# A hybrid decoder layer on eight cores: norm squares added in fours or eights, score jobs in pairs, ring blocks asked for earlier, smaller last tiles and a new order

## The chip, the cores and the metric

The kernel is one program for all eight cores of a Trainium2 chip (two dies of four cores). Each pair of cores takes one of the four sequences of the batch. The metric is the time on the device of the slowest core, in microseconds. A core has five engines: TensorE (PE, matmuls), ScalarE (ACT, activations), VectorE (DVE, elementwise work), GpSimd (POOL, here only the issuer of weight loads) and SyncE (SP, the issuer of all other transfers).

## The reference

One layer with model width 1024, for 4 sequences of 4096 tokens:

```
h = x + 1/2 * SwiGLU_1(RMSNorm(h))                 # hidden width 2816
z = RMSNorm(h) @ W_in -> c_q | c_kv | k_rope | z_pool
a = causal latent attention, 4 heads of 128 + 64 rotary columns
p = causal pooling over windows 2, 4, 8, 16, then a matmul per group
h = h + concat(a, p) @ W_out
h = h + CrossAttn(RMSNorm(h), RMSNorm(mem))        # 4 heads, 256 memory tokens
h = h + 1/2 * SwiGLU_2(RMSNorm(h))
out = RMSNorm(h)
```

All of it is float32 in the reference; the kernel multiplies in bfloat16 and accumulates in float32.

## The kernel before

**Two programs.** Even cores run the first part of a sequence (tiles of 512, 512, 512, 512, 256 and 304 tokens), odd cores the last (keys and values of all eight tiles of 512, and all other work for the last 464 + 512 + 512). Activations lie channels by tokens: eight chunks of 128 channels, each as wide as the tile. Both programs live in one kernel (`Variant`, `late` False or True); a branch on the core's number picks one.

**Steps.** An FFN is cut into hidden blocks of 128 (`f`), and these into four passes of 5, 5, 6 and 6. A step is one pass for some tiles (`STEPS`). For each block and tile PE does eight matmuls for the gate and eight for the up part (line 1078), ACT and DVE form the product, and after a pass the down matmuls (line 1089, eight outputs `m` of 5 or 6 matmuls) are added into the tile by DVE (line 1448). Weights for gate and up (`d_wgu`, 512 KB, five buffers and a few more late in the program) and for down (`d_wd`, 160 or 192 KB, three and later seven buffers) are loaded by POOL's queue, which turns float32 into bfloat16. A down block serves all tiles of its step.

**Norms.** For each of eight chunks ACT squares (line 1272), PE multiplies the squares by a matrix of ones and so sums over partitions into one PSUM bank (line 1069), ACT takes the logarithm and the exponential of it, and DVE applies the factor chunk by chunk (line 1411). Before, DVE added the squares of two chunks ahead of the matmul (line 1418) for the norms that are not in the list `single`; the others had a matmul for each chunk. The squares have three buffers.

**Attention.** A score job (line 1181) makes the scores of two heads against one block of 128 keys: two matmuls with 128 rows of keys and two with 64 rows (the rotary part), which use different halves of the array. ACT takes exponentials (line 1360), PE multiplies by the values (line 1191), DVE keeps the sums of the softmax in float32 (line 1580), and a float32 matmul with ones adds them over partitions at the end (line 1199). If a score job follows another directly, it begins with the 64-row matmuls (`rope_first`); after that the next one begins with the 128-row matmuls again.

**Ring.** The projections in and out and the two matmuls of cross attention (lines 1142, 1211, 1219, 1233) take their weights in blocks of 256 KB from a ring of four buffers that SP fills from HBM. `feed` asks for the next blocks as soon as one is taken: at most `deep` of them are loaded ahead.

**Order.** Nothing is scheduled at run time. When the kernel is built, `Plan` runs all jobs as streams against a rough model of costs: at each turn the job that could start first is placed, ties go to the lower priority number (`p_...` in the table `ORDER`), and banks are given by rank (`norm`, `unit`, `sc`, ...). Each engine then runs its list in that order and waits on semaphores. So a change of a cost, a rank or a priority moves instructions everywhere. `groups` says how many hidden blocks of a step are done for one tile before the next tile.

**Start and end.** SP asks for the constants, tile 0 in four parts and tile 1 in two, POOL for the first gate/up block; the next four blocks wait for parts of tile 0 (`first_gate`). At the end each tile gets its final norm and goes out in four transfers of two chunks.

## Time and profile before

| what | before |
|---|---|
| median of 3 runs | 1776.43 us |
| lowest and highest | 1775.67 and 1896.41 us |
| the profiled execution | 1780.42 us |
| its span on core 0, the slowest | 1778.9 us |
| slowest odd core (core 3) | 1764.6 us |
| PE busy on core 0 | 1715.1 us |

The span runs from the first to the last instruction of the slowest core; the execution's time is 1.5 us longer. In the rows below, an operation is named by its line in the kernel, its engine and what it writes and reads; `ps` is PSUM, `arena` the one large SBUF buffer. "Idle before" is the time in which the engine stood still just ahead of such an instruction, followed by what ended most of it. Matmuls are pipelined: the rate of the stream is read from the distance between starts, not from the duration of one. A row of windows gives the stretch, its length, the busy us of PE, PE's weight loads, DVE, ACT and POOL (with counts), the granted clock, the DMA share and GB/s. A few matmul records are missing, which is why a count can be 7 where eight were run.

### The profile page before, as it was taken

What the parts mean: (1) busy time and instruction counts of PE and PEld (TensorE: products, weight loads), DVE (VectorE), ACT (ScalarE), POOL (GpSimd) and SP (SyncE); (2) the same over time, 40 slices, a digit from 0 to 9 for tenths busy, and PEclk for the clock granted to TensorE, in tenths of its full rate; (3) what the DMA queues carried; (4) which work ended last, traced back from release to release, by engine and by line L of the source; (5) the groups of instructions that cost most, each with busy time, mean ns of one, the idle gap of its engine ahead of it and who ended that gap; (6) DMA issues with size and microseconds to landing.
All of it is one profiled execution on the core that took longest, in us unless ns stands there. A gap on an engine that the chain in (4) does not pass through costs nothing.

```text
span 1778.9 us, 31666 instructions; the slowest of 8 cores (1755.2 to 1778.9 us)
## 1 busy us (share of the span) xinstructions
PE 1715.1 (96%) x9310; PEld 899.4 (51%) x9483; DVE 1052.4 (59%) x2013; ACT 802.8 (45%) x1658; POOL 168.0 (9%) x321
## 2 busy tenths in 40 slices
PE   5999999999999999999999999999999998999996
PEld 2444454445455455445554445445555565555454
DVE  3574513257767576575576866466767754544456
ACT  4623232154626444454545562545636544433344
POOL 1011211000000000000010001000001120111110
PEclk9999999999999999999999999999999999999998
DMA  9499977633344334414543236443546666565554
GB/s 212 77 166 176 166 153 132 168 62 62 82 100 99 97 62 106 119 23 97 126 75 80 42 70 125 100 77 71 119 101 129 138 119 150 79 101 94 86 83 153
DMA packets 102429, 190.24 MB, mean 107 GB/s; under 512 B 26544, under 2 KB 48560, under 8 KB 101360
## 3 DMA queue, kind: packets, MB, share of 16 engines
q0 software_dynamic: 45584, 100.22, 37.1%
q1 hardware_dynamic: 56672, 87.89, 16.3%
q8 instruction: 86, 1.41, 0.3%
q14 instruction: 87, 0.71, 0.1%
HBM read 266.28 MB, written 21.74 MB: 162 GB/s over the span
## 4 chain that ended last, share of the span: by engine, by line
PE 90%; DMA 6%; issue 1%; DVE 1%; ACT 1%; POOL 0%; SPq 0%; DVEq 0%; ACTq 0%; POOLq 0%
PE ps L1078 42%; PE ps L1089 21%; PE ps L1181 5%; PE ps L1233 4%; PE ps L1219 4%; PE ps L1142 4%; PE ps L1211 3%; PE ps L1191 3%; PE ps L1069 2%; DMA arena<-w_out 1%; PE ps L1199 1%; DMA arena<-x 1%; DMA arena<-w_mkv 1%; DMA arena<-win_s 1%; DMA arena<-vo_s 1%
## 5 line engine op out<-in xcount | busy, mean ns | idle before, releaser
L1078 PE MATMUL ps<-arena 128*128 128x512 bf16 (+2 forms) x4149 | 809.0, 347 | 8.1 <-DVE arena L1411 2.6
L1078 PEld LDWEIGHTS ps<-arena 128*128 128x128 bf16 x4224 | 411.0, 98 | 366.8 <-issue 17.4
L1089 PE MATMUL ps<-arena 128*128 128x512 bf16 (+2 forms) x2058 | 413.0, 346 | 5.7 <-DMA arena<-w_out 1.2
L1448 DVE SCALAR_TENSOR_TENSOR arena<-ps,arena 128x512 f32<-128x512 f32 (+2 forms) x384 | 228.8, 608 | 158.7 <-PE ps L1089 154.7
L1089 PEld LDWEIGHTS ps<-arena 128*128 128x128 bf16 x2112 | 202.5, 98 | 178.6 <-issue 10.2
L1433 DVE TENSOR_TENSOR arena<-ps,arena 128x512 bf16<-128x512 f32 (+2 forms) x264 | 160.2, 608 | 133.6 <-PE ps L1078 114.4
L1422 DVE TENSOR_TENSOR arena<-ps,arena 128x512 f32<-128x512 f32 (+2 forms) x213 | 125.1, 588 | 174.7 <-ACT arena L1294 174.2
L1360 ACT ACTIVATE arena<-ps 128x512 bf16<-128x512 f32 (+6 forms) x316 | 131.2, 464 | 173.3 <-PE ps L1181 147.2
L1286 ACT ACTIVATE arena<-ps 128x512 f32<-128x512 f32 (+2 forms) x213 | 110.0, 517 | 188.7 <-PE ps L1078 166.4
L1272 ACT ACTIVATE arena<-arena 128x512 f32<-128x512 f32 (+5 forms) x248 | 129.7, 553 | 126.0 <-DVE arena L1418 79.2
L1411 DVE SCALAR_TENSOR_TENSOR arena<-arena 128x512 bf16<-128x512 f32 (+5 forms) x248 | 151.0, 658 | 32.6 <-ACT arena L1282 32.3
L1620 POOL DMA_DIRECT2D arena<-wgu x109 | 57.6, 528 | 928.8 <-PE ps L1078 885.1
L1294 ACT ACTIVATE arena<-arena 128x512 f32<-128x512 f32 (+2 forms) x213 | 116.8, 548 | 16.2 <-ACT arena L1290 1.1
L1290 ACT ACTIVATE arena<-arena 128x512 f32<-128x512 f32 (+2 forms) x213 | 117.2, 550 | 14.7 <-ACT arena L1286 0.4
L1580 DVE TENSOR_TENSOR arena<-arena 128x512 f32<-128x512 f32 (+5 forms) x268 | 123.6, 505 | 0.3 <-DVE arena L1580 0.2
L1181 PE MATMUL ps<-arena 128*128 128x512 bf16 (+11 forms) x627 | 109.6, 316 | 0.4 <-issue 0.2
L1219 PE MATMUL ps<-arena 128*128 128x512 bf16 (+2 forms) x380 | 76.0, 351 | 5.1 <-DMA arena<-xk_s 4.9
L1069 PE MATMUL ps<-arena 128*128 128x512 bf16 (+2 forms) x192 | 61.6, 352 | 20.0 <-ACT arena L1272 19.5
L1181 PEld LDWEIGHTS ps<-arena 64*128 64x128 bf16 (+2 forms) x632 | 43.0, 95 | 73.2 <-issue 47.0
L1233 PE MATMUL ps<-arena 128*128 128x512 bf16 (+2 forms) x379 | 74.3, 352 | 4.6 <-DMA arena<-vo_s 4.3
L1142 PE MATMUL ps<-arena 128*128 128x512 bf16 (+2 forms) x378 | 74.8, 346 | 2.2 <-DMA arena<-win_s 1.7
L1298 ACT ACTIVATE arena<-ps 128x512 bf16<-128x512 f32 x51 | 30.8, 604 | 99.7 <-PE ps L1078 99.7
(101 smaller groups left out, 1117.8 us busy)
## 6 DMA issues: line engine op xcount, KB each, us to landing
arena<-wgu POOLq DMA_DIRECT2D x110, 512.0 KB, 6.0
arena<-wdb POOLq DMA_DIRECT2D x80, 192.0 KB, 3.7
arena<-wda POOLq DMA_DIRECT2D x80, 160.0 KB, 3.7
arena<-win_s SPq DMA_DIRECT2D x48, 256.0 KB, 3.2
arena<-wo_s SPq DMA_DIRECT2D x48, 256.0 KB, 3.4
arena<-xk_s SPq DMA_DIRECT2D x48, 256.0 KB, 3.2
arena<-vo_s SPq DMA_DIRECT2D x48, 256.0 KB, 3.4
outT<-arena SPq DMA_DIRECT2D x16, 512.0 KB, 3.4
```

The lines of the kernel that those rows point to most:

```text
L1078: ins = e.matmul(ps[:, b, 0:self.fw(which, t)], lhsT=wt[:, 0 if kind == "gate" else 1, kc, :], rhs=self.ffn_in(which, t, kc), start=kc == ...
L1089: ins = e.matmul(ps[:, b, 0:N], lhsT=wt[:, (f - f0) * 128:(f - f0 + 1) * 128], rhs=self.product(si, f, t), start=f == f0, stop=f == f1 - 1)
L1142: ins = e.matmul(ps[:, b, 0:N], lhsT=wt[:, kc * 128:(kc + 1) * 128], rhs=self.UN[:, kc, part], start=kc == 0, stop=kc == 7)
L1181: ins = e.matmul(ps[0:kw, b[h], n0:n1], lhsT=self.KR[pr, ks] if rope else self.KVN[:, ks], rhs=self.QPE[pr, p, n0:n1] if rope else self.QA ...
L1219: ins = e.matmul(ps[:, b, 0:self.wq[t]], lhsT=wt[:, kc * 128:(kc + 1) * 128], rhs=self.HN[:, kc, 0:self.wq[t]], start=kc == 0, stop=kc == 7)
L1233: ins = e.matmul(ps[:, b, 0:self.wq[t]], lhsT=wt[:, kk * 128:(kk + 1) * 128], rhs=self.PX[:, kk, 0:self.wq[t]], start=kk == 0, stop=kk == 7)
L1272: e.activation(out=sq[j.slot][:, 0:N], in_=src, func=AF.Square).then_inc(S["sq"], 1)
L1360: e.activation(out=self.PT[j.slot][0:kw, n0:n1], in_=ps[0:kw, b, n0:n1], func=AF.Exp, scale=float(192.0 ** -0.5)).then_inc(S["ex"], 1)
L1411: e.scalar_tensor_tensor(out=dst, in0=src, scalar=SC[:, col:col + 1], in1=self.RSTD[j.slot][:, 0:N], op0=ALU.mult, op1=ALU.mult).then_inc( ...
L1422: e.tensor_tensor(out=self.EX[j.slot][:, 0:N], in0=ps[:, b, 0:N], in1=self.EX[j.slot][:, 0:N], op=ALU.mult).then_inc(S["m1"], 1)
L1433: e.tensor_tensor(out=self.product(si, f, t), in0=ps[:, b, 0:N], in1=silu[:, 0:N], op=ALU.mult).then_inc(S["prod"], 1)
L1448: e.scalar_tensor_tensor(out=h, in0=ps[:, b, 0:self.fw(which, t)], scalar=0.5, in1=h, op0=ALU.mult, op1=ALU.add).then_inc(S["dadd"], 1)
```

## The change

- Norms: the list `single` becomes a table `added` with one, two, four or eight per norm (2 where it has no entry, at most 2 for the query norm, 1 for the key/value and memory norms). With four or eight, DVE adds chunk after chunk into the first buffer in float32 and writes bfloat16 with the last add; PE then has one matmul for four or eight chunks.
- Score jobs: with `stick` (1 on even cores, 0 on odd ones) the planner places a following score job at once if it could start by then. Its model now knows which job of a pair is the cheaper one.
- Ring: `deep` 1 becomes 2 (even) and 3 (odd).
- Head: SP asks for the constants and tile 0 only; POOL waits for the second part of tile 0 and then asks for three gate/up blocks; tile 1 follows the first of these. A small activation loads ACT's table early.
- Last pieces: the even program's tile of 304 becomes pieces of 176 and 128 in the last step, the odd one's second half of 256 becomes 128 and 128. In the last step the down weights are loaded once for each of three groups of tiles.
- The planner's costs are new, it knows that a chain of matmuls can start before its last input (`lead`), and all ranks, priorities and groups are new.
- The float32 sums of the softmax stay as they are.

```diff
+E5 = FIRST[5][1]
+PIECES = {False: {6: (5, 0, E5 - 128), 7: (5, E5 - 128, E5)}, True: {8: (7, 0, 256), 9: (7, 256, 384), 10: (7, 384, 512)}}
+LAST_DOWNS = {False: ((4,), (6,), (7,)), True: ((8,), (9,), (10,))}
+HEAD = 3
...
     def run(self):
...
             self.put(j)
+            if self.stick and j.kind == "sc":
+                s.head = next(s.gen)
+                if s.head is not None and s.head.kind == "sc" and (self.start(s.head) or 1e9) < self.free["pe"] + 0.05:
+                    j, s.head = s.head, None
+                    self.put(j)
...
+    def added(self, n):
+
+        if n[0] in ("kvn", "mem"):
+            return 1
+        most = self.k["added"].get(n, 2)
+        return min(most, 2) if n[0] == "qn" else most
...
-            if pairs:
-                self.sq_lock.put(0)
-                yield Job("dve", "sqa", n + (c,), 0.15 + 0.54 * w, [("sq",) + n + (c - 1,), got], slot=(first, sl))
-                got = ("sqa",) + n + (c,)
+            if many > 1:
+                if c % many == 0:
+                    first, before = sl, got
+                    continue
+                yield Job("dve", "sqa", n + (c,), 0.064 + 0.54 * w, [before, got], slot=(first, sl))
+                got = before = ("sqa",) + n + (c,)
                 self.sq_slots.put(sl, got)
+                if c % many != many - 1:
+                    continue
+                sl = first
+                self.sq_lock.put(0)
...
-            for m in range(8):
+            for g, m in itertools.product(range(len(self.downs[si])), range(8)):
                 sl, freed = yield from self.wd_slots.get()
...
     def head_gpsimd(self, e, S):
-        e.dma_start(out=self.WGU[0], in_=self.dr["wgu"][0][0]).then_inc(S["d_wgu0"], 16)
+        e.wait_ge(S["d_h0_1"], 16)
+        for f in range(HEAD):
+            e.dma_start(out=self.WGU[f], in_=self.dr["wgu"][0][f]).then_inc(S["d_wgu%d" % f], 16)
```

Three places show what moves. First PE on the even cores, in the attention of the third tile (lines 1181 and 1209 are score jobs, 1191 and 1219 the matmuls with the values, 1078/1105 gate and up, 1089/1117 down; the first number is that of before). Before:

```order
L1089 MATMUL ps<-arena 128x512 x6
L1181 MATMUL ps<-arena 128x512 x4
L1089 MATMUL ps<-arena 128x256 x6
L1181 MATMUL ps<-arena 128x512 x4
L1191 MATMUL ps<-arena 128x512 x4
L1181 MATMUL ps<-arena 128x512 x8
```

Now:

```order
L1105 MATMUL ps<-arena 128x304 x16
L1209 MATMUL ps<-arena 128x512 x8
L1219 MATMUL ps<-arena 128x512 x4
L1105 MATMUL ps<-arena 128x304 x24
L1105 MATMUL ps<-arena 128x512 x16
L1209 MATMUL ps<-arena 128x512 x8
```

Single score jobs of four matmuls became runs of eight, two jobs side by side. Over the program, adjacent pairs go from 18 to 79.

Second PE on the odd cores, in the attention of their second own tile. Before:

```order
L1181 MATMUL ps<-arena 128x512 x8
L1166 MATMUL ps<-arena 128x512 x2
L1191 MATMUL ps<-arena 128x512 x4
L1089 MATMUL ps<-arena 128x464 x5
L1181 MATMUL ps<-arena 128x512 x8
L1191 MATMUL ps<-arena 128x512 x4
```

Now:

```order
L1209 MATMUL ps<-arena 128x512 x4
L1096 MATMUL ps<-arena 128x512
L1105 MATMUL ps<-arena 128x464 x8
L1209 MATMUL ps<-arena 128x512 x4
L1219 MATMUL ps<-arena 128x512 x4
L1209 MATMUL ps<-arena 128x512 x4
```

Here the pairs are broken up; over the program they go from 82 to 49.

Third the end of POOL's queue on the odd cores (wgu gate and up, wdb down weights of the last two passes). Before:

```order
L1620 DMA arena<-wgu 128x2048 x7
L1626 DMA arena<-wdb 128x768 x7
L1620 DMA arena<-wgu 128x2048
L1626 DMA arena<-wdb 128x768
L1620 DMA arena<-wgu 128x2048 x3
L1626 DMA arena<-wdb 128x768 x9
```

Now:

```order
L1657 DMA arena<-wdb 128x768 x7
L1651 DMA arena<-wgu 128x2048 x6
L1657 DMA arena<-wdb 128x768 x8
L1651 DMA arena<-wgu 128x2048 x5
L1657 DMA arena<-wdb 128x768 x25
```

The queue now ends in 25 loads of down weights, 16 of them loads of the same eight blocks for the second and third group.

## Rows read from the trace of the kernel before

**Rows 1.** The page, part 1: the span, then engine, busy us, share, instructions.

```profile
span 1778.9 us, 31666 instructions; the slowest of 8 cores (1755.2 to 1778.9 us)
...
PE 1715.1 (96%) x9310; PEld 899.4 (51%) x9483; DVE 1052.4 (59%) x2013; ACT 802.8 (45%) x1658; POOL 168.0 (9%) x321
```

**Rows 2.** The page, part 2: 40 equal slices, busy tenths of PE, DMA share in tenths.

```profile
PE   5999999999999999999999999999999998999996
...
DMA  9499977633344334414543236443546666565554
```

**Rows 3.** Cores: span and mean granted clock.

```profile
core 0: 1778.9 us, clock 0.994
...
core 3: 1764.6 us, clock 0.994
...
core 6: 1772.9 us, clock 0.994
```

**Rows 4.** Waits of PE, core 0: line, releaser, total us, times, longest.

```profile
PE ps L1069 <- ACT arena L1272: 19.5, 8, 12.0
PE ps L1219 <- DMA arena<-xk_s: 4.9, 2, 4.0
PE ps L1233 <- DMA arena<-vo_s: 4.3, 2, 2.5
...
PE ps L1142 <- DMA arena<-win_s: 1.7, 2, 1.3
...
PE ps L1211 <- DMA arena<-wo_s: 1.4, 2, 0.8
```

**Rows 5.** Chain of waits, core 1: start us, us, what.

```profile
316.07 48.35 PE ps L1078 x224
```

**Rows 6.** Groups by line, core 0: count, busy, mean ns, idle before and releaser.

```profile
L1272 ACT ACTIVATE arena<-arena 128x512 f32<-128x512 f32 (+5 forms) x248 | 129.7, 553 | 126.0 <-DVE arena L1418 79.2 <-PE ps L1069 26.8 <-DMA arena<-x 5.1
...
L1620 POOL DMA_DIRECT2D arena<-wgu x109 | 57.6, 528 | 928.8 <-PE ps L1078 885.1 <-DMA arena<-x 14.6 <-PE ps L1211 12.1
...
L1418 DVE TENSOR_TENSOR arena<-arena 128x512 bf16<-128x512 f32 (+2 forms) x64 | 41.0, 641 | 12.6 <-ACT arena L1272 12.3
```

**Rows 7.** Timeline of PE, core 0, attention: start us, us, line, form, count.

```profile
1040.91 1.67 PE L1181 MATMUL ps<-arena 128*128 128x512 bf16 x8
1042.41 1.03 PE L1191 MATMUL ps<-arena 128*128 128x512 bf16 x4
...
1045.00 0.92 PE L1181 MATMUL ps<-arena 128*128 128x512 bf16 x4
1045.85 1.90 PE L1078 MATMUL ps<-arena 128*128 128x512 bf16 x8
```

**Rows 8.** Chain of waits, core 0, 1440 to 1530 us; then page, part 6.

```profile
1478.61 7.19 DMA arena<-xk_s
...
1498.82 5.96 DMA arena<-vo_s
...
arena<-xk_s SPq DMA_DIRECT2D x48, 256.0 KB, 3.2
```

**Rows 9.** Window of core 0: us, busy by engine, clock, DMA share, GB/s.

```profile
100.00:200.00 100.00, 94.57 (x487) 47.51 (x496) 56.30 (x107) 26.58 (x49) 17.65 (x33) 1.00 0.97 172
```

**Rows 10.** Timeline of core 0, the end.

```profile
1756.82 2.59 PE L1089 MATMUL ps<-arena 128*128 128x256 bf16 x20
...
1763.80 2.99 ACT L1272 ACTIVATE arena<-arena 128x304 bf16<-128x304 f32 x8
1764.06 3.25 DVE L1411 SCALAR_TENSOR_TENSOR arena<-arena 128x256 f32<-128x256 f32 x8 [1.21 <-ACT arena L1282]
...
1768.54 3.65 DVE L1411 SCALAR_TENSOR_TENSOR arena<-arena 128x304 f32<-128x304 f32 x8 [1.22 <-ACT arena L1282]
```

**Rows 11.** Windows of core 3, the same columns, attention of the odd program.

```profile
1000.00:1200.00 200.00, 196.36 (x943) 89.95 (x942) 118.02 (x191) 88.03 (x159) 20.58 (x39) 0.99 0.55 108
1200.00:1400.00 200.00, 195.89 (x989) 82.45 (x986) 157.42 (x284) 122.63 (x239) 17.94 (x34) 1.00 0.44 78
```

More of the change, by code:

```diff
@@ L57 @@
 ORDER = {
-    False: dict(norm=1, ntail=2, unit=7, down=9, prep=9, proj=3, small=0, sc=9, pv=9, tail=2, out=7, xs=9, xo=3, xsum=8,
-              p_norms=5, p_chain=7, p_attn=5, p_in=7, p_fin=7, p_down=7, p_unit=9, p_prod=5, p_dadd=5,
-              p_keys=3, p_q=5, p_pool=8, p_exp=5, p_acc=6, p_tail=1, p_radd=8, p_xexp=3, four=0, early_out=4,
-              deep=1,
-              single=(('ffn1', 0), ('ffn1', 2), ('ffn1', 4), ('ffn2', 0), ('ffn2', 3), ('fin', 3), ('fin', 4), ('fin', 5), ('mix', 1), ('mix', 2), ('mix', 4), ('mix', 5), ('xat', 4), ('xat', 5)),
-              groups=(5, 1, 1, 2, 1, 2, 1, 1, 1, 3, 1, 2, 2, 1, 1, 2, 1, 2, 2, 3)),
@@ L70, with __init__ @@
 }
 class Job:
[L76 removed]
+    def __init__(self, eng, kind, key, cost, after, bank=None, slot=None, freed=(), src=None, sem=None, inc=1, table=None, size=0, near=None, lag=0.0, lead=()):
         self.eng, self.kind, self.key, self.cost, self.after = eng, kind, key, cost, tuple(after) + tuple(freed)
@@ L119, in put @@
             cost = j.cost
-            if j.kind == "sc" and self.order["pe"][-1].kind == "sc":
-                cost -= 0.2
+            if j.eng == "pe":
+                self.row = j.kind == "sc" and not self.row
+                if j.kind == "sc" and not self.row:
+                    cost -= 0.2
             self.free[j.eng] = t + cost
-            fin = t + cost + self.LAT[j.eng]
+            fin = t + cost + self.LATER.get(j.kind, self.LAT[j.eng])
         assert j.name not in self.fin, j.name
@@ L138, in soon @@
     def soon(self, *names):
-        while not all(n in self.fin and self.fin[n] <= self.free["pe"] + 1.0 for n in names):
+        while not all(n in self.fin and self.fin[n] <= self.free["pe"] + 2.0 for n in names):
             yield None
@@ L231, in __init__ @@
         self.k = ORDER[late]
+        self.downs = {si: (tiles,) for si, (_, tiles, _, _) in enumerate(self.steps)}
+        self.downs[len(self.steps) - 1] = LAST_DOWNS[late]
         self.xslot = {(w, t): i for w, t, i, _ in XSLOT[late]}
@@ L1266, in scalar @@
                 w.wait_ge(*D[n])
-            if kind == "sq":
+            if kind == "warm":
+                w.wait_ge(*D["ones",])
+                e.activation(out=self.TS16[:, 0:1], in_=self.ONES[:, 0:1], func=AF.Ln).then_inc(S["warm"], 1)
+            elif kind == "sq":
                 w.wait_ge(*D[j.src])
@@ L1417, in vector @@
                 one, two = j.slot
-                e.tensor_tensor(out=self.SQH[one][:, 0:N], in0=self.SQ[one][:, 0:N], in1=self.SQ[two][:, 0:N], op=ALU.add).then_inc(S["sqa"], 1)
+                done = k[-1] % many == many - 1
+                e.tensor_tensor(out=(self.SQH if done else self.SQ)[one][:, 0:N], in0=self.SQ[one][:, 0:N], in1=self.SQ[two][:, 0:N], op=ALU.add).then_inc(S["sqa"], 1)
             elif kind == "m1":
```

254 lines of the change are left out of this document (131 added, 123 removed).

## The prediction, made before the changed kernel was run

> **What bounds the kernel now.** I read the busy table first [rows 1]: TensorE (PE) is busy 1715.1 of 1778.9 us, VectorE (DVE) 1052.4, ScalarE 802.8. The slices [rows 2] say that this is no mean over different stages: PE is at nine tenths or more in all but the first slice, one late in the program (eight tenths) and the last. Its granted clock is 0.994 of 2.4 GHz in the mean [rows 3]. So the time is PE's own work plus two ends, and what a change is worth is what it takes out of PE's queue or out of the few places where PE stands still. Then the cores [rows 3]. The chip runs two programs: even cores (0, 2, 4, 6) take the first part of a sequence, odd ones the last. The slowest even core ends at 1778.9 us, the slowest odd one at 1764.6, so an edit must help both: if only the even program gets faster, the odd one sets the time from 14 us below on. Next the waits of PE on core 0 [rows 4]: 19.5 us for the squares of norms (12.0 of it once, before the first matmul), and 12.3 us in four rows for blocks of weights that the SP queue loads into the ring (xk_s, vo_s, win_s, wo_s). The rate of the stream comes from a stretch that nothing disturbs [rows 5]: 224 matmuls of 512 columns in 48.35 us, 0.216 us each.
>
> The sum is made against the profiled execution, 1780.4 us (span 1778.9 and 1.5 around it). The median of the runs is 1776.4, 4.0 lower.
>
> **The change, part by part.** *Norm sums.* Each norm squares eight chunks on ScalarE and sums them over partitions by a matmul with ones on PE. Before, one or two squares were added on DVE ahead of a matmul; now the table `added` says one, two, four or eight. Counted over the order, the even program goes from 202 such matmuls to 101. With their widths (512, 304, 256 and, in the new last pieces, 176 and 128 columns) that is 164.3 against 72.8 matmuls of 512 columns; 91.5 x 0.216 = **19.8 us** less PE work. The odd program goes from 170 to 82, 156.3 against 61.5 full ones: 94.8 x 0.216 = **20.5 us**. DVE gets the adds: 64 become 173 on the even cores, 91.5 more of full width at 0.641 us [rows 6], 59 us. DVE has 726 us to spare [rows 1], so I cost them at nothing; their cover is that PE has other matmuls between a norm's squares and its use. If that cover were gone they would cost what they last (a rival below). Every add also reads two SBUF tiles while GpSimd issues the weight loads. The rows show 0.528 us per issue on GpSimd [rows 6] beside a DVE that is busy 59% of the time, and nothing stretched to the length of an add. The Trainium skill ("SBUF — State Buffer", Who interferes with whom) says that a VectorE instruction with two SBUF inputs holds off a GpSimd instruction that reads SBUF; by it some issues would take up to an add longer, by the row none does, and the sum goes by the row.
>
> *Score jobs.* A score job is four matmuls, two of 128 rows and two of 64 rows that run side by side. When two jobs stand next to each other, the second begins with the 64-row pair that the first ended with. In the attention of core 0 [rows 7] two adjacent jobs go from 1040.91 to 1042.41, 1.50 us, while a single one takes from 1045.00 to 1045.85, 0.85 us: a pair saves 0.20 us. The even program had 18 pairs of its 158 jobs and now has 79: 61 x 0.20 = **12.2 us** less. In the odd program `stick` is 0 and the new order has 49 pairs where the old had 82 of 168: 33 x 0.20 = **6.6 us more**. Here the change works against itself, on the cores that are next in line to be the slowest.
>
> *Ring blocks.* `deep` goes from 1 to 2 (even) and to 3 (odd): one or two more blocks are asked for ahead. On the even cores the chain runs through loads of 7.19 us (xk_s) and 5.96 us (vo_s) [rows 8], while the median load lands in 3.2 us; these are the narrow last tiles, where a block's matmuls last under 1.1 us. One more block ahead covers about one such stretch, not the slow landings beside weight loads. The bounds are 0 and the 12.3 us of the four wait rows [rows 4]; I take **8 us**, nearer to the upper end because the two long chain pieces make up most of those waits. For the odd cores I take 1. The Trainium skill ("DMA: Bandwidth & Descriptors", Anatomy of one DMA) gives, for a DMA issued from GpSimd, a fixed 2.0 us plus bytes at 436 GB/s, by my estimate 2.6 us for such a block: with it the loads of [rows 8] would be less than half as long and the term about 4 us.
>
> *Head.* The first three gate/up weights are asked for once the second part of tile 0 has landed, tile 1 after the first weights. That could bring the first gate matmul forward by up to 5 us. But the DMA engines are the limit there: at nine tenths in the first slice [rows 2] and still at 0.97 with 172 GB/s from 100 to 200 us [rows 9], and no byte is saved. An earlier start is paid back in that stretch. I take 0, bounds -5 and +3 (tile 1 now comes later). The activation table is loaded earlier, under the same wait for x: 0.
>
> *Last pieces.* The even program's last tile (304 columns) is now 176 and 128, the odd one's 256 is 128 and 128. After the last down matmul (1759.4) core 0 still needs 19.5 us: 4.4 until the last norm starts its squares, 2.99 us of squares and 3.65 us of applying at 304 columns, then the output [rows 10]. At 128 columns I expect 1.3 and 1.6 us less for squares and applying (by the step of applying from 3.25 us at 256 columns to 3.65 at 304, scaled for the squares), 0.4 less between them and about 3 less ahead of them, since the piece before is smaller too: 6 us less (even). From 256 columns, on the odd cores, it is 4 us. Against it, every group loads the eight down weights again: 16 more loads of 192 KB, 3.1 MB. At the 172 GB/s of a full DMA system that is 18 us of transfer inside a stretch in which PE has 12 us of down matmuls (48 each of 256, 176 and 128 columns, 0.216 us scaled by width) and some 7 us of gates and ups left, and the outputs want the same engines. I set 6 us of new waiting on the even cores and 3 on the odd ones, bounds 0 and 12. Net **0** and **-1**. The clock may fall to 1.2 GHz earlier in this stretch; while loads pace PE that costs nothing.
>
> *The rest of the order.* All priorities are new. On the odd cores PE idles 3.6 and 4.1 us in the two windows from 1000 to 1400 us, in attention [rows 11]; a new order can remove this or not, bounds 0 and 7.7, I take **5**. On the even cores some loads stand closer to their use; as nearest rows, PE's other DMA waits are 0.4 to 2 us each, I add **2**, bounds 0 and 8. The float32 softmax sums are as before.
>
> **The sum.** Even: 1780.4 - 19.8 - 12.2 - 8 - 0 + 2 = 1742.4. Odd: 1764.6 + 1.5 - 20.5 + 6.6 - 1 - 1 - 5 = 1745.2. The odd program becomes the slowest, just. The profiled execution stood 4.0 over the median with a core 0 that was 6 us over the next even core [rows 3]; how much of this the odd cores share is not shown, so I take half of it off: **1743 us**, 0.981 of before.
>
> **Rivals.** (a) *More is gained*: the ring waits go wholly (12.3), the odd cores' attention stalls too (7.7), and the start is kept (5). Even 1733, odd 1737, less the 4 of the median: about 1734. For it: each of these stalls has its own row. Against: the full DMA system ahead of 200 us. (b) *Given back*: the odd program keeps only its PE work, 1766.1 - 13.9 = 1752, the narrower last piece gives 4 and the reloaded down weights take their upper bound of 12: 1760. For it: 33 pairs lost and 25 loads in a row at the end of its queue. (c) *Slower*: in-order DVE becomes the cover that fails. An add waits for ScalarE's square, and behind it stand the gate products that free PSUM banks. Before, 64 adds had 12.6 us of idle ahead of them, 0.2 us each, and ScalarE's squares waited 79.2 us for adds to give back their three buffers [rows 6]. If 109 more adds stood exposed with their wait and length, 109 x 0.2 + 59 = 81 us against some 42 gained: 1776 + 39 = 1815. It decides only where DVE is full; its share of the span is 59% and would be 64%, and PE waits 19.5 us on norms in all, most of it at the ends. (d) *It does not do what it says*: the pairs save nothing because the next instructions absorb it, even 1755: within 2% like the forecast.
>
> **Chances.** A difference of 2% (35 us, time 1741) is about what a measurement of this kernel tells from no change. Forecast with its near neighbourhood 0.45, (a) 0.28, (b) 0.18, (d) 0.06, (c) 0.03. The forecast stands only 2 us above the 2% line, so a part of it (0.14) falls with (a) on the faster side: faster 0.42, same 0.55, slower 0.03. The range takes in (a) and (b) and the ends of the tail and ring terms, 1726 to 1764, and leaves out (c).
>
> **What would show it.** PE's ones matmuls: about 101 with some 20 us less; score runs of eight in the even cores' attention; ring waits of PE on core 0 under 5 us; the slowest core an odd one, within some us of the even ones; DVE adds near 173 at 0.64 us and DVE under 70%; PE waiting for wdb in the last 30 us. I am wrong if the even cores stay above 1755 (ring or tail), if the odd ones gain under 10 us, or if PE waits on DVE in the middle of the span.

## The result, and the profile after

The changed kernel takes 1794.7 us (median; 1792.8 to 1794.9 in the runs that are compared), the kernel before beside it 1777.2. The ratio is 1.0098, 95% interval 1.0084 to 1.0112: slower, by half of what the 2% line asks, and 31 us above the upper end of the forecast range. Some executions of all these kernels have a die at a lower clock throughout: they are left out of every time and ratio below, and that die out of every mean over cores.

The page of the changed kernel, core 0: part 1 (busy us, share, instructions), then part 4, the chain that ended last by engine.

```profile
PE 1705.8 (95%) x9526; PEld 899.0 (50%) x9526; DVE 1106.4 (62%) x2150; ACT 800.5 (45%) x1685; POOL 176.3 (10%) x337
...
PE 82%; DMA 13%; issue 2%; DVE 1%; ACT 1%; POOL 0%; SPq 0%; DVEq 0%; ACTq 0%; POOLq 0%
```

The span is 1793.0. PE is busy 9.3 us less than in [rows 1], although some 32 us of its work were taken out, and it stands still for 87 us where it stood still for 64. DMA is 13% of the chain; before it was 6%. The cores (span, mean granted clock):

```profile
core 0: 1793.0 us, clock 0.984
core 1: 1777.7 us, clock 0.991
core 2: 1782.6 us, clock 0.988
core 3: 1766.6 us, clock 0.993
...
core 6: 1790.2 us, clock 0.984
```

Beside [rows 3], the even cores lost most and their clock fell by a hundredth. A busy PE at the lower of its two levels (1.2 GHz) counts as busy, so part of the loss hides inside the 1705.8. Added up over slices of 2 us (busy time times what the granted clock lacks of 1.00), the lower level took 15.7 us out of core 0's busy time; before it took 4.0. Of the 11.7 us more, 5.6 fall behind 1740 us. The trace of before also has 173 matmul records fewer than weight loads, so that its busy time reads somewhat low. PE's waits on core 0, whole span (line and releaser, us in all, times, longest):

```profile
PE ps L1096 <- DVE arena L1451: 24.8, 8, 16.4
PE ps L1117 <- DMA arena<-wdb: 10.6, 11, 2.2
PE ps L1170 <- DMA arena<-win_s: 8.3, 4, 3.3
PE ps L1105 <- DMA arena<-wgu: 8.2, 5, 3.6
PE ps L1144 <- DMA arena<-w_mkv: 5.0, 1, 5.0
...
PE ps L1117 <- DMA arena<-wda: 4.4, 4, 2.2
PE ps L1239 <- DMA arena<-wo_s: 3.9, 2, 3.3
```

L1096 is the ones matmul, L1105 gate/up, L1117 down, L1144 the memory's keys and values, L1170 the input projection, L1239 the output one. Of the first row 16.4 us stand ahead of the very first matmul, where it was 12.0: the squares of all eight chunks are now added before PE gets its one matmul. The two ring waits that the forecast wanted gone (xk_s 4.9, vo_s 4.3 in [rows 4]) are gone: 0.7 and 0.3. In their place stand waits for loads that had no row worth a term before. Windows of the changed kernel, core 0 (from:to, length, busy us of PE, PEld, DVE, ACT, POOL, granted clock, DMA share, GB/s):

```profile
80.00:330.00 250.00, 238.68 (x1189) 116.43 (x1187) 108.03 (x192) 67.91 (x144) 41.88 (x79) 0.99 0.87 169
330.00:600.00 270.00, 260.91 (x1383) 133.67 (x1382) 174.19 (x338) 119.41 (x238) 16.36 (x31) 0.99 0.37 76
600.00:1000.00 400.00, 395.03 (x2166) 203.29 (x2165) 273.62 (x511) 195.77 (x386) 23.67 (x45) 1.00 0.41 86
1000.00:1400.00 400.00, 393.17 (x2249) 204.90 (x2248) 279.74 (x580) 211.98 (x481) 28.59 (x55) 1.00 0.45 93
1400.00:1700.00 300.00, 297.68 (x1787) 171.26 (x1785) 170.63 (x331) 127.98 (x262) 44.65 (x85) 1.00 0.65 114
```

The kernel before, the first two of these windows:

```profile
80.00:330.00 250.00, 242.50 (x1204) 118.80 (x1226) 109.19 (x192) 72.52 (x149) 41.48 (x78) 1.00 0.90 165
330.00:600.00 270.00, 266.16 (x1407) 138.07 (x1434) 167.83 (x325) 122.12 (x243) 17.42 (x33) 1.00 0.41 86
```

PE lost 9 us more to standing still between 80 and 600 us, and two of those windows ran at 0.99. PE's waits for loads between 80 and 600 us add up to 19.4, 19.3, 15.5 and 17.8 us on cores 0, 2, 4 and 6, before to 7.8, 5.5, 4.7 and 4.3.

Matched by their place in the program (a step's last down add or product), core 0 was 13.6 us behind the kernel before at 228 us, 7.8 behind at 424, 9.7 at 533, and only 6.8 ahead at 1718, where the forecast had 32. Then it ends 14.1 behind. Core 3 was 9.4 ahead at 204 us, 12 ahead at 1497, 5.6 ahead at 1602 and ends 2.0 behind. So there are three places: the early and middle loads of the even program, a single step of 8 to 10 us on the odd one, and the end on both.

### The profile page after: what moved, and what is told of

It is laid out like the page before. It is cut to its first block, busy times and chain, and to the rows that moved or that the text cites. A ratio compares the mean times of both kernels' runs of the same rounds, so it can differ in the third digit from the quotient of the medians.

```text
span 1793.0 us, 32375 instructions; the slowest of 8 cores (1766.6 to 1793.0 us)
## 1 busy us (share of the span) xinstructions
PE 1705.8 (95%) x9526; PEld 899.0 (50%) x9526; DVE 1106.4 (62%) x2150; ACT 800.5 (45%) x1685; POOL 176.3 (10%) x337
## 4 chain that ended last, share of the span: by engine, by line
PE 82%; DMA 13%; issue 2%; DVE 1%; ACT 1%; POOL 0%; SPq 0%; DVEq 0%; ACTq 0%; POOLq 0%
PE ps L1105 38%; PE ps L1117 18%; PE ps L1209 4%; PE ps L1261 4%; PE ps L1247 4%; PE ps L1170 4%; PE ps L1239 3%; PE ps L1219 2%; DMA arena<-wgu 2%; DMA arena<-wdb 2%; DMA arena<-x 1%; DMA arena<-win_s 1%; DMA win_s<-arena 1%; DMA arena<-w_in 1%; DMA arena<-wda 1%
## 5 line engine op out<-in xcount | busy, mean ns | idle before, releaser
L1105 PE MATMUL ps<-arena 128*128 128x512 bf16 (+4 forms) x4320 | 815.7, 345 | 13.4 <-DMA arena<-wgu 8.2
L1105 PEld LDWEIGHTS ps<-arena 128*128 128x128 bf16 x4320 | 418.1, 98 | 376.4 <-issue 29.2
L1117 PE MATMUL ps<-arena 128*128 128x512 bf16 (+4 forms) x2160 | 421.4, 346 | 16.1 <-DMA arena<-wdb 10.6
L1117 PEld LDWEIGHTS ps<-arena 128*128 128x128 bf16 x2160 | 209.3, 99 | 197.0 <-issue 29.1
L1481 DVE SCALAR_TENSOR_TENSOR arena<-ps,arena 128x512 f32<-128x512 f32 (+4 forms) x392 | 228.4, 597 | 117.2 <-PE ps L1117 114.9
L1466 DVE TENSOR_TENSOR arena<-ps,arena 128x512 bf16<-128x512 f32 (+4 forms) x270 | 160.6, 598 | 138.1 <-PE ps L1105 122.3
L1455 DVE TENSOR_TENSOR arena<-ps,arena 128x512 f32<-128x512 f32 (+4 forms) x219 | 125.5, 576 | 138.7 <-ACT arena L1325 136.9
L1317 ACT ACTIVATE arena<-ps 128x512 f32<-128x512 f32 (+4 forms) x219 | 110.8, 506 | 221.6 <-PE ps L1105 190.9
L1303 ACT ACTIVATE arena<-arena 128x512 f32<-128x512 f32 (+6 forms) x256 | 133.0, 543 | 133.4 <-DVE arena L1451 85.4
L1391 ACT ACTIVATE arena<-ps 128x512 bf16<-128x512 f32 (+5 forms) x316 | 126.2, 469 | 101.7 <-PE ps L1209 84.2
L1442 DVE SCALAR_TENSOR_TENSOR arena<-arena 128x512 bf16<-128x512 f32 (+6 forms) x256 | 152.1, 644 | 20.4 <-ACT arena L1313 20.0
L1451 DVE TENSOR_TENSOR arena<-arena 128x512 f32<-128x512 f32 (+6 forms) x173 | 106.7, 617 | 50.4 <-ACT arena L1303 44.2
L1325 ACT ACTIVATE arena<-arena 128x512 f32<-128x512 f32 (+4 forms) x219 | 117.7, 539 | 16.0 <-ACT arena L1321 0.7
L1321 ACT ACTIVATE arena<-arena 128x512 f32<-128x512 f32 (+4 forms) x219 | 118.0, 540 | 14.8 <-ACT arena L1317 0.4
L1170 PE MATMUL ps<-arena 128*128 128x512 bf16 (+2 forms) x384 | 73.4, 347 | 8.3 <-DMA arena<-win_s 8.3
L1657 POOL DMA_DIRECT2D arena<-wdb x96 | 50.7, 531 | 290.1 <-PE ps L1117 277.7
L1239 PE MATMUL ps<-arena 128*128 128x512 bf16 (+2 forms) x384 | 74.2, 351 | 3.9 <-DMA arena<-wo_s 3.9
L1247 PE MATMUL ps<-arena 128*128 128x512 bf16 (+2 forms) x384 | 74.7, 347 | 0.7 <-DMA arena<-xk_s 0.7
```

What stands on the lines that cost most here:

```text
L1105: ins = e.matmul(ps[:, b, 0:self.fw(which, t)], lhsT=wt[:, 0 if kind == "gate" else 1, kc, :], rhs=self.ffn_in(which, t, kc), start=kc == ...
L1117: ins = e.matmul(ps[:, b, 0:N], lhsT=wt[:, (f - f0) * 128:(f - f0 + 1) * 128], rhs=self.product(si, f, t), start=f == f0, stop=f == f1 - 1)
L1170: ins = e.matmul(ps[:, b, 0:N], lhsT=wt[:, kc * 128:(kc + 1) * 128], rhs=self.UN[:, kc, part], start=kc == 0, stop=kc == 7)
L1239: ins = e.matmul(ps[:, b, 0:self.wq[t]], lhsT=wt[:, q * 128:(q + 1) * 128], rhs=rhs, start=n == 0, stop=n == 7)
L1247: ins = e.matmul(ps[:, b, 0:self.wq[t]], lhsT=wt[:, kc * 128:(kc + 1) * 128], rhs=self.HN[:, kc, 0:self.wq[t]], start=kc == 0, stop=kc == 7)
L1303: e.activation(out=sq[j.slot][:, 0:N], in_=src, func=AF.Square).then_inc(S["sq"], 1)
```

## The experiments

The time is the slowest core's, and single cores vary by 5 to 10 us from run to run. For the causes I therefore use beside it the mean end of the four even and of the four odd cores (standard error 0.3 to 1.8 us). e1 and e10 have only two times each, and no ratio:

```
                                 even     odd    ratio to before (95%)
before                          1770.7  1758.7
changed                         1788.2  1770.9   1.0098 (1.0084-1.0112)
e1  reloads of 16 columns       1778.2  1765.3
e2  one load for all pieces     1783.0  1773.0   1.0110 (1.0062-1.0159)
e3  adds of 16 columns          1786.9  1770.1   1.0100 (1.0081-1.0119)
e4  ones matmuls again          1796.0  1781.8   1.0156 (1.0127-1.0186)
e5  last step as before         1772.0  1762.9   1.0022 (1.0006-1.0039)
e6  pairs without their saving  1803.3  1779.2   1.0179 (1.0142-1.0216)
e7  first loads as before       1787.5  1773.6   1.0132 (1.0099-1.0165)
e8  stores behind keys' loads   1785.2  1761.5   1.0081 (1.0058-1.0104)
e9  e5, slower loads planned    1752.0  1757.3   0.9922 (0.9901-0.9943)
e10 changed, loads thinned      1751.0  1738.6
e11 before, loads thinned       1757.1  1747.2   0.9909 (0.9884-0.9934)
e12 control: e5 + e8            1770.5  1754.4   1.0019 (0.9995-1.0043)
e13 slower loads, 80-330 us     1759.5  1754.7   0.9945 (0.9922-0.9968)
e14 slower loads everywhere     1753.1  1755.6   0.9926 (0.9898-0.9955)
e15 e14, settings searched      1742.2  1742.9   0.9835 (0.9814-0.9857)
```

### The end: e1, e2, e5

The changed kernel, core 0, PE's waits from 1690 us on:

```profile
PE ps L1117 <- DMA arena<-wdb: 8.8, 10, 2.2
PE ps L1096 <- DVE arena L1451: 5.3, 4, 3.6
PE ps L1105 <- DMA arena<-wgu: 3.6, 1, 3.6
```

and its windows there:

```profile
1740.00:1750.00 10.00, 10.00 (x97) 8.43 (x95) 5.33 (x14) 6.89 (x16) 4.22 (x8) 0.99 0.59 69
1750.00:1760.00 10.00, 6.37 (x87) 5.84 (x85) 6.09 (x19) 4.16 (x14) 3.17 (x6) 0.87 1.08 235
1760.00:1770.00 10.00, 6.27 (x46) 4.30 (x44) 5.69 (x15) 2.08 (x5) 1.58 (x3) 0.50 1.09 205
1770.00:1780.00 10.00, 4.40 (x28) 2.66 (x27) 7.05 (x21) 4.33 (x16) 0.00 (x0) 0.50 0.61 192
```

Before, PE waited for no load there; its only idle rows were 4.0 us for squares. Now ten down groups wait for their reloaded weights, the DMA engines are full (1.08), and after the first waits the clock is at 0.50, the lower level. In the timeline of core 0 two groups of six matmuls of 176 columns show it:

```profile
1756.88 0.64 PE L1117 MATMUL ps<-arena 128*128 128x176 bf16 x6 [2.21 <-DMA arena<-wdb]
1758.95 1.04 PE L1117 MATMUL ps<-arena 128*128 128x176 bf16 x6 [1.43 <-DMA arena<-wdb]
```

```
e1:  cols = 16 if again else (f1 - f0) * 128
     e.dma_start(out=self.WD[j.slot][:, 0:cols], in_=src[:, 0:cols])
e2:  LAST_DOWNS = {False: ((4, 6, 7),), True: ((8, 9, 10),)}
e5:  PIECES, LAST_OUT, LAST_DOWNS and the last entries of STEPS as before the change
```

> The changed kernel with its instruction order, but each of the 16 down-weight loads that the last step repeats moves 16 columns of 768 (the last tile's later pieces are then multiplied by whatever the buffer holds). Theory A (the repeated loads set the end: two rounds of 8 loads through three buffers, with matmul groups of only 0.4 to 0.7 us between them): even programs end 11 to 17 us earlier, odd ones 5 to 9, the time is 1779 to 1784. Rival B (the narrow pieces themselves, their extra norms and the lower granted clock cost the end, whatever the loads do): less than 4 us, 1791 to 1795.

> The pieces stay, but all tiles of the last step use one load of each down weight, as before the change; only the instructions after about 1690 us are in another order. Theory A: 9 to 15 us off the even programs, 4 to 9 off the odd ones, time 1780 to 1786. Rival B (narrow pieces and their norms): within 3 us of 1794.7.

> The changed kernel with the last step as before the change: the early program's last tile whole, the late one's in two pieces, one load of each down weight; only the instructions after about 1690 us differ. The traces have the changed kernel 5 to 7 us ahead of the kernel before at 1700 us on cores 0 and 2 and 14 to 19 behind at the end. Theory A2 (pieces and reloads together cost that): even programs end 18 to 22 us earlier than in the changed kernel, odd ones 9 to 13, time 1772 to 1778. Rival (only the loads cost, 5 to 8 us, as thinning them showed): 1786 to 1790.

e1: 1782.2 and 1785.0 us; even -10.0, odd -5.6. e2: even -5.2, odd +2.1, the time unmoved. e5: 1779.4 us, even -16.2, odd -8.0, each 1 to 2 us short of what theory A2 said. Theory A fell short as well: e1 is 1 us under it on the even cores, and e2 came out at the rival's time. The end costs 16 and 8 us, not 0 and -1. About 10 and 6 of it are the reloads. The rest belongs to the pieces: PE's row for the adds of the last norms (L1096 behind L1451), from 1690 us on, is 11.2 to 11.3 us on all four even cores in e2 and 7.7 to 9.2 in e1, against 5.3 to 7.7 in the changed kernel and 4.5 in e5. So part of what the loads no longer cost came back as a wait for norms that all end together. No run changed these norms alone.

The expectation of e1 speaks of three buffers. In the last step the down weights have seven, the three of the start and four more. The chain of core 0 shows what the loads cost there:

```profile
1748.80 10.01 DMA arena<-wdb
...
1760.53 10.80 DMA arena<-wdb
```

The 17 loads of down weights issued from 1743 us on land after 8.6 us in the median; over the whole kernel it is 4.2. In e1 the repeated ones move 4 KB and land after 2.6.

### The sums, the adds and the pairs: e3, e4, e6

```
e3:  N = N if done else 16        (DVE adds that aren't the last of their four or eight)
e4:  for r in range(max(1, many // 2)): ins = e.matmul(ps[:, b, 0:N], lhsT=self.ONES, ...)
e6:  rope_first = False
```

> The changed kernel with its order, but the 110 (even) and 114 (odd) adds of squares that are not the last of their four or eight work on 16 columns, so that some 60 us of VectorE's work go and the sums leave squares out. Theory: the adds are hidden everywhere but ahead of the first units and in the last norms: 2 to 5 us come off, time 1790 to 1793. Rival (adds on the path, on VectorE or through the three buffers of squares): 10 us or more, under 1785.

> The changed kernel with its order, but each matmul with ones is issued twice where it sums four chunks and four times where it sums eight, as many as pairs would have needed: 55 more in the even program (10.9 us at 215.7 ns for 512 columns), 57 in the odd one (12.1 us); the sums come out too large by that factor. Theory C (TensorE is the bound, so the matmuls removed are worth their own time): 10 to 12 us slower, 1805 to 1807. Rival D (TensorE waits for loads just behind, so that much of what is taken out is waited instead): 3 to 7 us slower, 1798 to 1802.

> The changed kernel with its order, but the second job of two score jobs in a row no longer begins with its rotary half, so that none of the 79 (even) and 49 (odd) pairs saves its 0.20 us. Theory C (TensorE is the bound in attention): 16 us slower on the even programs, 10 on the odd ones, time 1806 to 1812. Rival D (ScalarE's exponentials or loads set the pace around the pairs): 0 to 6 us, 1795 to 1801.

e3: even -1.3, odd -0.8, time 1793.3. DVE is busy 46 us less (1106.4 and 1059.9 on core 0) and nothing beyond the error is gained: the length of the adds is off the path, and rival (c) of the prediction with it. (The adds' waits for ScalarE stay in e3.) e4: even +7.8 of 10.9, odd +10.9 of 12.1, time 1801.5. The ones matmuls were worth 72% of their time on the even program and 90% on the odd one, so theory C holds on the odd cores, and the even ones lie between it and rival D. That PE waits for loads just behind is rival D's account of the missing 28%; it was not tried by itself. e6: even +15.1 of 15.8, odd +8.3 of 9.8; a pair saves 0.19 and 0.17 us. That is theory C, and rival (d) of the prediction is refuted. So the two savings on which the change rests are real.

### The head: e7

```
for f in range(HEAD):
    if f: e.wait_ge(S["d_h0_%d" % f], 16)
    e.dma_start(out=self.WGU[f], ...)
# tile 1 without its wait; unit 3 behind x(0, 3), unit 4 behind the first weights
```

> The changed kernel with its order, but the first loads are released as before the change: the first gate and up weights at once, those of units 1 to 3 behind chunks 1 to 3 of tile 0, that of unit 4 behind the first weights, tile 1 behind tile 0 without a wait. Theory E (the delayed head loads cause what the even programs lose between 90 and 200 us, some 13 us against the order's own forecast): 5 to 12 us faster, 1783 to 1790. Rival F (that loss belongs to the order of TensorE's work against the loads of the attention's and the memory's weights): the start of the first units goes back by 1 to 3 us and nothing is gained, 1794 to 1798.

Even -0.7, odd +2.7: the head is worth nothing either way, as forecast. In the changed kernel the first gate matmul of core 0 comes at 19.54 us where before it came at 21.89 (e7: 21.94), and two waits behind it, 1.9 and 0.7 us, give that back.

### The odd program's step: e8

SP's queue on core 3 of the changed kernel (start, us, instructions), then PE:

```profile
1485.16 10.04 SPq L1774 DMA_DIRECT2D outT<-arena  x4
1495.29 23.44 SPq L1766 DMA_DIRECT2D arena<-xk_s  x5
```

```profile
1514.96 3.37 PE L1247 MATMUL ps<-arena 128*128 128x512 bf16 x8 [9.62 <-DMA arena<-xk_s]
```

SP works in order. The stores of the first finished tile wait for its final norm, and the keys' loads for the last cross-attention stand behind them. Before, core 3 issued the loads at the same moment:

```profile
1488.27 7.48 SPq L1743 DMA_DIRECT2D outT<-arena  x4
1495.84 33.31 SPq L1735 DMA_DIRECT2D arena<-xk_s  x8
```

The first of these loads lands at the same time in both kernels, 19 us after its issue, at 1514.8 us. Before, PE came to it at 1521.3 us and didn't wait; now it is there at 1505.3, waits 9.6 us, and most of the 12 us that the odd program had won goes to a queue that hadn't moved.

```
outs = [j for j in sp if j.kind == "out" and j.key[0] == 0]
rest = [j for j in sp if j not in outs]
at = [n for n, j in enumerate(rest) if j.name == ("ring", "xk", 7, 7)][0] + 1
sp[:] = rest[:at] + outs + rest[at:]        # late program only
```

> The changed kernel, but in the late program SP issues the four stores of the first finished tile behind the eight loads of the last tile's cross-attention keys instead of ahead of them. In the trace of core 3 those loads are issued at 1495.3 us, right behind the stores, and TensorE waits 9.6 us for the first. Theory G (the load is late because it stands behind stores that wait for the final norm): the wait goes and the odd programs are 7 to 10 us earlier from 1560 us on. Rival H (the 22 weight loads that GpSimd issues from 1474 us on keep the DMA engines busy, whoever is first): 3 us or less. The time stays at 1792 to 1796 in both, since core 0 sets it.

The first two rows of SP and PE on core 3 of e8:

```profile
1474.01 50.16 SPq L1772 DMA_DIRECT2D arena<-xk_s  x8
1524.26 3.17 SPq L1780 DMA_DIRECT2D outT<-arena  x4
```

```profile
1511.09 1.89 PE L1253 MATMUL ps<-arena 128*128 128x512 bf16 x8
```

The loads are issued 21 us earlier, the first four land after 3.6 to 4.0 us, and PE doesn't wait. The odd cores' end is 9.4 us earlier in the mean. Theory G holds. The time fell by more than I expected (1787 to 1791, expected 1792 to 1796); the even cores, whose program is untouched, were 3 us better in these runs, which is about twice the error.

### The order against the loads: e9 to e14

The order is written by a planner that forecasts when each load lands. The change made it more hopeful: ahead of 330 us it counts on a landing 0.6 us after the transfer (before: 1.0) and 335 KB per us (320), later on 0.6 (2.2) and up to 400 (300), in bytes as they lie in HBM. Set beside the trace of core 0 load by load, it is early in two places. The nine loads that GpSimd issues between 85 and 96 us land 2.5 to 4.6 us later than planned (for the load of w_in issued at 87.6 us it says 5.2 us; it took 8.35 by the chain). And of SP's 16 writes of prepared weights to HBM (win_s, wo_s) eleven take at least 1 us longer than planned, two of them 10. GpSimd's 53 loads from 100 to 262 us are on time in the median. In this stretch the chain of the changed kernel runs through loads and stores almost alone (start us, us, what):

```profile
87.61 8.35 DMA arena<-w_in
...
96.02 7.46 DMA win_s<-arena
...
104.01 4.84 DMA arena<-w_in
...
117.60 6.02 DMA win_s<-arena
...
124.67 7.54 DMA arena<-w_mkv
...
132.45 3.61 PE ps L1144 x16
```

and PE reaches the memory's matmuls with nothing left in front of them. Core 0, 20 us windows:

```profile
80.00:100.00 20.00, 17.83 (x84) 8.07 (x82) 12.57 (x23) 9.58 (x19) 4.77 (x9) 0.96 0.91 136
100.00:120.00 20.00, 20.00 (x90) 8.86 (x89) 13.76 (x25) 1.41 (x2) 4.75 (x9) 0.95 0.75 140
120.00:140.00 20.00, 15.04 (x77) 7.82 (x76) 5.79 (x11) 3.54 (x7) 2.75 (x5) 0.91 0.93 180
```

Between 100 and 120 us PE doesn't idle, yet the mean clock is 0.95. Slices of 2 us show where it is low:

```profile
98.00:100.00 2.00, 2.00 (x7) 0.78 (x6) 1.97 (x4) 0.63 (x1) 0.00 (x0) 0.62 1.02 210
100.00:102.00 2.00, 2.00 (x6) 0.73 (x5) 0.00 (x0) 0.00 (x0) 0.00 (x0) 0.53 0.72 238
102.00:104.00 2.00, 2.00 (x11) 0.88 (x9) 0.00 (x0) 0.00 (x0) 0.00 (x0) 1.00 0.32 112
```

PE idles for 2.2 us up to 97.4, is at the lower level for most of the 4 us from 98 on, and then at full clock again. This wait cost its length and 1.7 us more.

```
e9:   in Plan.put:  prep = 80.0 < t < 330.0
      took = j.size / ((300e3 if j.eng == "pool" else 250e3) if prep else ...)
      fin = begin + took + shared + (3.5 if prep else 1.5) + j.lag      # 0.6 before
e10, e11:  cols = 16 if j.slot < 3 and <the buffer has been filled> else <all>
e12:  e5 + e8, and at_slots = [*range(self.nat), *list(self.lent)[1:]]
e13:  e12 + prep rates and (3.5 if prep else 0.6);   e14: e12 + e9's
```

> The kernel with the last step of before (the one above), with the same settings, but the planner that writes the order counts on slower loads: between 80 and 330 us 300 and 250 KB per us instead of 335 and 330 and a landing 3.5 us after the transfer instead of 0.6, later 1.5 instead of 0.6. Nothing else changes, but the order on every engine does. Theory W (the changed kernel's order puts work so close behind the loads it needs that TensorE waits for loads, and its clock falls with each wait): the even programs, at a mean of 1772.0 in the one above, end at 1745 to 1758, the odd ones, at 1762.9, at 1750 to 1760; time 1752 to 1765. Rival X (what is lost by 1700 us is not tied to loads: DVE, banks or the planner's costs of TensorE): within 5 us of 1778.6, or slower, since an order made for another forecast is no longer tuned.

> The changed kernel with its order, but of the loads of gate, up and down weights those into the three buffers that are never used for anything else move 16 columns each once the buffer has been filled (about 90 of 107 gate/up loads and 140 of 176 down loads); the matmuls use what is there. Theory W: the waits for loads go and with them most of what the even programs lost, 22 to 32 us: even 1757 to 1766, odd 1750 to 1757. Rival X: only the tail's reloads count, 8 to 12 us on even, 5 to 8 on odd.

> The kernel before with its order and the same loads thinned. Theory W: it has little to gain, 3 to 10 us on the even programs (its ring and weight waits after 1400 us) and 2 to 6 on the odd ones; the changed kernel, thinned, is then ahead of it on the even programs by 0 to 10 us in spite of its longer end. Rival X: it gains as much as the changed kernel does without its tail.

> The changed kernel with the last step of before, with the stores of the late program's first finished tile behind the loads of the last tile's cross-attention keys, and with one of the six buffers that the early program lends to products left out. No other change to the planner. Control: even programs as with the last step of before, 1768 to 1776, odd ones 9 to 11 lower than there, 1751 to 1755; time 1772 to 1780.

> The control, but the planner counts on 300 and 250 KB per us and a landing 3.5 us after the transfer between 80 and 330 us, and on the changed kernel's loads elsewhere. Theory W1 (the loss sits in the stretch in which the attention's and the memory's weights are prepared): even programs 10 to 16 us under the control, 1756 to 1762. Rival W2 (the loss sits in the weights' landing later on, after 330 us): even within 4 us of the control. Odd 1748 to 1756 in both.

> The one above, and from 330 us on a landing 1.5 us after the transfer instead of 0.6. Theory W1: within 3 us of the one above. Theory W2: 8 to 15 us under the control and so under the one above. With both, even 1748 to 1756; odd 1748 to 1757. Time 1752 to 1760, faster than the kernel before by 0.9 to 1.3%.

e10: even -37.2, odd -32.3, more than either theory had; e11: even -13.6, odd -11.5, also more. The difference is what matters: with the loads out of the way the changed kernel gains 23.6 and 20.8 us more than the kernel before, and is then 6.1 and 8.6 us ahead of it. Some 10 and 6 us of that difference are the reloads of e1.

e9 changes only what the planner believes, and with it the order: 1761.5 us where e5 had 1779.4 over all its runs, even -20.0, odd -5.6. In this order the early program's products share a buffer with the pool weights while those are in use, so its mixing weights come out as others; instructions and sizes are the same. e12 to e14 leave that buffer out and repeat it cleanly. Against e12 the even programs gain 11.0 with slower loads planned for the preparations alone (theory W1: 10 to 16) and 6.4 more with slower landings later (W2 said 8 to 15, W1 under 3). Both stretches count, the preparations more. The odd programs don't gain (+0.3, +1.2), as expected. e14 is faster than before by 0.74%, less than the 0.9 to 1.3% that I expected.

PE's waits for loads, in us, mean of the four even cores, by stretch (us of the span):

```
                  80-330   330-600   600-1690
before              3.2       2.4        9.3
changed            10.4       7.6        9.5
e12 control        11.6       8.8        9.9
e13                 0.1       9.8        7.3
e14                 0.0       6.4        4.5
e15                 0.0       3.6        6.0
```

The waits go mainly where the planner was made careful: 13 us fewer from e12 to e13, where the even programs gain 11.0, and 6 fewer from e13 to e14, where they gain 6.4. No order planned with other costs than those of the loads was run, so what another order by itself is worth is not known.

### A kernel faster than both: e15

```
e14 with (280e3, 250e3) and 3.5 / 1.5, and ORDER = {False: dict(norm=..., added=..., groups=...), ...}
the stores stand where the planner puts them, behind the last tile's ring loads
```

The priorities, groups and `added` were searched against the planner's own forecast with these loads, and with them `deep` and `stick`. The search gave the even program `deep` 1, as before the change, and `stick` 0, and the odd one 2 and 1. The plan has 75 pairs on the even and 58 on the odd cores, and 98 and 69 ones matmuls.

> The planner counts on 280 and 250 KB per us and 3.5 us between 80 and 330 us, on 1.5 us later, and the settings of the orders (priorities, groups, which norm adds how many) are searched against that forecast: it ends 15 us earlier for the early program and 17 for the late one than with the changed kernel's settings. Theory W (the forecast with honest loads is what the chip follows): even 1736 to 1746, odd 1738 to 1746, time 1742 to 1752. Rival (search only fits the forecast's other errors): 1752 to 1762.

Measured: 1746.7 us (1745.7 to 1748.0), 0.9835 of before, interval 0.9814 to 0.9857. Page of its slowest core (core 5, an odd one, so not to be set beside core 0's pages above), parts 1 and 4, then core 0's windows from 80 us on:

```profile
PE 1699.9 (97%) x8253; PEld 779.2 (45%) x8253; DVE 1080.3 (62%) x1801; ACT 766.0 (44%) x1394; POOL 196.6 (11%) x375
...
PE 93%; DMA 4%; DVE 1%; issue 1%; ACT 1%; DVEq 0%; SPq 0%; ACTq 0%; POOLq 0%
```

```profile
80.00:330.00 250.00, 250.00 (x1264) 123.16 (x1263) 113.00 (x197) 67.53 (x141) 42.17 (x79) 1.00 0.76 138
330.00:600.00 270.00, 266.70 (x1439) 138.75 (x1438) 185.62 (x363) 124.20 (x254) 18.56 (x35) 1.00 0.51 115
```

PE doesn't stand still once between 80 and 330 us, core 0's mean clock is back at 0.994, and the even and odd programs end within 1 us of each other in the mean. How much of the last 11 us (even) and 13 us (odd), against e14, is the search and how much the slightly slower loads planned was not separated. Nor was the kernel before tried with such a planner, so 0.9835 is no measure of the change's edits alone.

## Why the prediction was wrong

The forecast was 1.9% faster and the result is 1.0% slower. That both lie within 2% of before, the outcome that had 0.55, is luck: the sign was wrong. On the even cores the steps of the sum come to -38 us; measured are +17.5. By its own steps:

- **Norm sums, -19.8 and -20.5.** The mechanism holds. At e4's price (7.8 us for 50.7 full-width matmuls, 0.154 us each; odd 10.9 for 56.2, 0.194) they were worth, by this estimate, 14 and 18 us: 29% and 10% less than the term.
- **DVE adds, 0.** Right: 1.3 and 0.8 us (e3). GpSimd's issues of gate and up weights stayed at 528 ns each with 109 more adds. That issuing a load is an instruction of the kind that an add can hold off was the prediction's own step, and nothing here bears it out.
- **Score pairs, -12.2 and +6.6.** Right: 61 x 0.19 = 11.7 and 33 x 0.17 = 5.6 (e6).
- **Ring blocks, -8: failed.** The waits named went from 9.2 to 1.0 us. But win_s and wo_s went from 3.1 to 12.2, so that the four rows of core 0 are 13.2 us where they were 12.3: the same ring took the gain back at other places. The 2.6 us for a block that the prediction estimates beside the term, from a figure for loads that GpSimd issues, lies under what these loads of SP take, 3.0 to 3.6 us in the median. No run set `deep` back by itself.
- **Head, 0.** Right (e7).
- **Last pieces, 0 and -1: failed.** 16 and 8 us (e5). The term set 18 us of transfer against some 19 us of PE work and took 6 for what wouldn't fit, with the upper bound at 12. The reloads don't get the DMA engines to themselves: of the 5.5 MB that core 0 moves between 1743 and 1774 us, 2.1 are SP's, outputs mostly, so that the 16 reloads take 30 us from the first issue to the last landing, not 18. And a reload can be issued only when one of the seven buffers comes free: at 8.6 us to the landing that allows (an estimate) one group of down matmuls per 1.2 us, where a group lasts 0.3 to 0.7. Some 10 and 6 us are the reloads (e1), the rest goes with the pieces. The sentence that a low clock costs nothing while loads pace PE is true only of the waiting; the matmuls between two waits took 1.04 us for 0.64.
- **The rest of the order, +2 with bounds 0 and 8: failed, the largest miss.** Ring and order together were to give -6 us on the even programs. By what e5, e4 and e6 leave (17.5 - 16.2 + 11.7 + 14) they cost some 27. Up to 1690 us the waits for loads account for 12.6 of these (14.9 us before, 27.5 now, mean of the even cores) and, on core 0, the lower clock for about 6; the remainder isn't split. I bounded the term by PE's DMA waits in the old trace, but these rows are what the old order left over; they say how well it was spaced, not how badly a new one can be. That the planner had become more hopeful about loads stood in the diff, and [rows 9] with the DMA engines at 0.97 showed where that would break.
- **Odd attention stalls, -5.** Partly there: in the two windows of [rows 11] core 3 idles 4.4 us where it idled 7.7. But it was not the place that mattered. The odd program lost 9 us behind stores in SP's queue (e8), which the forecast didn't look at, since that queue's instructions stood in the same order as before. It was the PE side that had moved against it.
- **The odd program sets the time.** Wrong: the even one does, by 17 us in the mean.

The clock deserves its own line: core 0 went from 0.994 to 0.984 over the span, 11.7 us of full-speed work while PE was busy, beside 23 us more of standing still. No term had it but for the last step, where it was put at nothing.

Rival (b) came nearest in kind (given back at the end) and was still 35 us short, since it gave the even program nothing to lose. Rival (c) was nearer in time, 20 us over, by a cause that e3 shows to be absent.

## What to carry to other kernels

When a change rewrites an order, the waits in the old trace are no bound for the new one: compare the scheduler's forecast of each load with its landing in the trace, and plan with the slower figure where the DMA engines are full. Saved matmuls and late loads are the same currency: what is taken out of TensorE is kept only if every in-order queue that feeds it, stores included, is moved up by as much. And before splitting the last tile, count the buffers between the repeated loads and their use, and take the landing time of that stretch, not the kernel's median: a piece whose groups of matmuls are shorter than landing time over buffers waits for its weights (here 8.6 us over seven buffers, 1.2 us, against groups of 0.3 to 0.7).

## What the runs showed of the hardware

Some waits of TensorE cost more than their length. Core 0 of the changed kernel idled 2.2 us up to 97.4 us; the granted clock was then 0.62 and 0.53 in the two slices of 2 us from 98 us on, without idling, and 1.00 behind them. It idled 5.0 us up to 132.4 us, with 0.65 and 0.50 in the two slices from 132 us on, and 1.00 behind. Each time the lower level took some 1.5 to 1.7 us. Not every such wait did this: of the eight idle stretches of core 0 over 2 us between 80 and 1740 us six were followed by slices at the lower level, and two, of 3.3 us at 448 and 2.6 us at 1267, by none. The kernel before, whose longest wait for a load between 80 and 1400 us was 1.8 us, has no slice under 1.00 there. Behind the waits of the last step the clock was at 0.50, the 1.2 GHz level, from 1758 us to the end; before, it was at 1.00 in the last step until the last matmuls, and at 0.50 from 1766 us on. Eight cores at work held the upper level over nearly the whole span (0.993 to 0.997 in the mean in e15, PE busy 97% on the slowest core).

The same load takes different times by its company. The median landing of the keys' blocks on core 3 is 3.1 us over the whole kernel and 20.4 us for the five issued between 1470 and 1520 us, with 22 weight loads from GpSimd around them and SP's own stores ahead; in e8 the first four, issued 21 us earlier, took 3.6 to 4.0. Down weights of 192 KB take 4.2 us in the median of core 0 and 8.6 us in the last step, where the DMA engines are full; cut to 4 KB there (e1) they take 2.6.
